# Stick-breaking heads with one function table for exponential and logarithm

### What is the reference?

```python
def stick_breaking_attention(q, k, v, q_norm_g, k_norm_g, out_g):
    ...
    for blk in range(seq // SB_BLOCK):
        ...
        logits = jnp.einsum('bhqd,bhkd->bhqk', qh[:, :, t0:t1], kh[:, :, :t1]) * scale
        mask = jnp.arange(t1)[None, :] < jnp.arange(t0, t1)[:, None]
        log_keep = jnp.where(mask, jax.nn.log_sigmoid(-logits), 0.0)
        log_between = lax.cumsum(log_keep, axis=3, reverse=True) - log_keep
        weight = jnp.where(mask, jnp.exp(jax.nn.log_sigmoid(logits) + log_between), 0.0)
        blocks.append(jnp.einsum('bhqk,bhkd->bhqd', weight, vh[:, :, :t1]))
```

### What does the change do?

A load of the table set that holds both Exp and Ln is issued ahead of the first head, and again behind the square root in the seventh. A function that is in the set in place is given no load of its own.

```diff
+            act.preload_act_table_set("natural_log_exp_and_others")
             softplus(0)
             for h in range(NH):
                 if h == NH - 2:
                     act.wait_ge(var_ready, NT)
                     act.activation(ystd, yvar, ACT.Sqrt, scale=1.0 / HD, bias=eps(1)).then_inc(std_ready, 1)
+                    act.preload_act_table_set("natural_log_exp_and_others")
                 if h + 1 < NH:
                     softplus(h + 1)
                 if h == NH - 2:
```

### Where does the old version spend its time?

One profiled execution on the slowest core, in us unless ns is written; L12 is line 12 of the kernel. 1 busy time (PEld: TensorE's weight loads), 2 busy tenths in 40 slices (PEclk: granted clock), 3 DMA queues, 4 the chain that ended last, 5 costly groups with the idle time before them and its releaser, 6 DMA issues.

```text
span 2577.3 us, 49404 instructions
## 1 busy us (share of the span) xinstructions
PE 2444.0 (95%) x20418; PEld 1423.1 (55%) x20418; DVE 1083.1 (42%) x2217; ACT 425.1 (16%) x856; POOL 204.4 (8%) x256
## 2 busy tenths in 40 slices
PE   5999999796999999999999999789999998999999
PEld 2444677653344444433333333476745677888888
DVE  5563545414333333333333333366246444555551
ACT  2411243412000000000000000011324301111100
POOL 0000000000111111111211111300000000000000
PEclk9999999897999999999999999789999999999999
DMA  7433000106999999999999999651031022322221
GB/s 278 162 116 113 2 2 1 68 1 249 414 421 421 421 422 421 421 421 422 421 421 420 421 421 399 213 182 66 16 115 34 33 98 66 97 68 66 90 68 55
DMA packets 143760, 550.47 MB, mean 214 GB/s; under 512 B 16936, under 2 KB 52852, under 8 KB 94256
## 3 DMA queue, kind: packets, MB, share of 16 engines
q1 hardware_dynamic: 127104, 515.22, 50.5%
q0 software_dynamic: 13984, 31.53, 3.5%
q10 hardware_dynamic: 2576, 2.36, 0.3%
HBM read 537.25 MB, written 16.78 MB: 215 GB/s over the span
## 4 chain that ended last, share of the span: by engine, by line
PE 91%; DVE 3%; ACT 2%; DMA 2%; issue 1%; POOL 1%; SPq 0%; POOLq 0%; DVEq 0%; ACTq 0%
PE psum L2728 26%; PE psum L2744 13%; PE psum L2312 12%; PE psum L3063 10%; PE psum L3092 5%; PE psum L2833 4%; PE psum L2964 2%; PE psum L2649 2%; PE psum L2801 2%; PE psum L2472 2%; PE psum L3033 2%; DMA ring<-in_ada_w 1%; PE psum L2591 1%; PE psum L2617 1%; PE psum L2918 1%
## 5 line engine op out<-in xcount | busy, mean ns | idle before, releaser
L2728 PE MATMUL psum<-ring,arena 128*32 128x512 f32 x6144 | 667.6, 594 | 10.0 <-DVE arena L1815 6.6
L2728 PEld LDWEIGHTS psum<-ring,arena 128*32 128x32 f32 x6144 | 196.7, 110 | 452.7 <-issue 452.1
L2744 PE MATMUL psum<-ring,arena 128*32 128x256 f32 x6144 | 338.4, 379 | 2.3 <-DVE arena L1849 2.1
L2744 PEld LDWEIGHTS psum<-ring,arena 128*32 128x32 f32 x6144 | 201.6, 110 | 146.3 <-issue 22.1
L1815 DVE STREAM_TRANSPOSE arena<-arena 128x768 f32<-128x768 f32 x33 | 32.3, 979 | 512.4 <-PE psum L2728 512.4
L2312 PE MATMUL psum<-hT,ring 128*128 128x512 f32 x496 | 225.1, 610 | 3.3 <-ACT hT L878 3.3
L808 POOL DMA_INDIRECT arena<-h_rows,small x102 | 108.0, 1059 | 1273.4 <-issue 666.6
L1066 ACT ACTIVATE arena<-arena 128x768 f32<-128x768 f32 x32 | 27.0, 843 | 822.9 <-DVE arena L1835 822.9
L2312 PEld LDWEIGHTS psum<-hT,ring 128*128 128x128 f32 x496 | 95.5, 196 | 120.9 <-issue 119.1
L3063 PE MATMUL psum<-ring 128*128 128x256 f32 x704 | 159.1, 379 | 0.5 <-ACT arena L864 0.5
L3063 PEld LDWEIGHTS psum<-ring 128*128 128x128 f32 x704 | 133.7, 190 | 19.1 <-ACT arena L864 0.9
(11 more groups left out here) (437 smaller groups left out, 2869.1 us busy)
## 6 DMA issues: line engine op xcount, KB each, us to landing
ring<-in_exp_w SPq DMA_DIRECT2D x384, 1024.0 KB, 12.7
ring<-in_w_in SPq DMA_DIRECT2D x15, 2048.0 KB, 7.8
ring<-in_ada_w SPq DMA_DIRECT2D x12, 2048.0 KB, 8.2
ring<-in_w_ffn_in SPq DMA_DIRECT2D x22, 1024.0 KB, 7.6
expert_rows<-arena POOLq DMA_DIRECT2D x128, 96.0 KB, 5.9
ring<-in_w_ffn_out SPq DMA_DIRECT2D x8, 1408.0 KB, 7.1
ring<-in_w_out SPq DMA_DIRECT2D x2, 2048.0 KB, 7.7
ring<-in_w_o SPq DMA_DIRECT2D x2, 2048.0 KB, 7.6
```

The costliest lines, as they stand in the source:

```text
L2728: ins = mm(bank[s][q * SG:(q + 1) * SG, :], XG[:, k, s * SG:(s + 1) * SG], w[:, q], start=(k == 0), stop=(k == KD - 1))
L2744: ins = mm(bank[3 + s // 2][q * SG:(q + 1) * SG, (s % 2) * 256:(s % 2 + 1) * 256], aT2k[:, s, k // 2, k % 2, :], w2_slot(k)[:, q * 256:(q ...
```

### How long did it take before?

| | before |
|---|---|
| median of three runs | 2580.38 us (2580.04 to 2586.54) |
| the profiled execution | 2579.08 us, its span 2577.3 us |
| busy share of the span: TensorE, VectorE, ScalarE | 95%, 42%, 16% |
| mean granted clock of TensorE | 0.969 |
| granted clock of TensorE, 375 to 398 us | 0.93 |
| granted clock of TensorE, 459 to 480 us | 1.00 |
| granted clock of TensorE, 480 to 492 us | 0.57 |
| granted clock of TensorE, 510 to 530 us | 0.67 |
| TensorE idle in 355 to 530 us, waiting for `weights` | 8.8 + 2.9 + 1.6 us |

### What was expected?

It took the heads as a loop through TensorE, VectorE and ScalarE, bounded by loads in the chain of waits: 6.4 + 2.6 = 9.0 us less, clock up to 4 us either way, giving 2571.3 us, from 2565 to 2577.

### What happened to the run time?

The edit saved 0.55% of the run time.

The changed kernel takes 2565.72 us (median of 8 runs, 2560.94 to 2573.04), the one before 2580.21 us (8 runs, 2578.71 to 2587.38). The ratio is 0.9945 with a 95% interval of 0.9928 to 0.9961, so 14.2 us less, 10 to 18.6. The profiled execution took 2565.81 us.

What follows compares the result with a forecast made beforehand.

Steps and rivals of the forecast that it cites:

- the loads ahead of the weights stand in TensorE's way, 5 x 1.28 = 6.4 us: Stick-breaking heads: five loads ahead of the weights' exponential start only after TensorE's values product, and TensorE stands still; 6.4 us.
- TensorE's waits for ScalarE's exponential, 8.8 us in five: Heads: waits total 8.8 us, longest 2.9, so taking 1.28 us from each leaves a rest; no other wait takes over.
- two loads more in the seventh head's chain are worth 2.6 us: Seventh head: loads ahead of exponential and logarithm are both in the chain, 2 x 1.28 = 2.6 us.
- the loads ahead of the logarithm in the other heads are hidden: Heads: the load ahead of the logarithm is mostly hidden, because TensorE works on the recurrence meanwhile.
- the new loads cost nothing: Load behind the root runs while ScalarE waits for the next logits; the one ahead of the heads falls in a wait.
- the clock may give or take up to 4 us either way: Granted clock 0.57 between 480 and 492 us; shorter waits may give a little back or shift its fall, up to 4 us.
- VectorE could stand close behind and halve the gain: Rival in the five waits: VectorE's masking or recurrence halves each 1.28 us, a clock drop costs 2; about 2577 us.
- everything behind the heads moves forward by the same amount: Behind the heads: all work depends on them and should move forward by the same amount, the sum of 9.0 us.

### Why was the prediction right in its cause and 5 us short?

- **That the loads ahead of the weights stand in TensorE's way, 5 x 1.28 = 6.4 us.** The five loads were the right ones, and one of them was mis-sized. In the second, fourth, sixth and seventh head the way through ScalarE became shorter by the whole load. In the fifth head TensorE had steps of the recurrence to do meanwhile and waited only 0.26 us for ScalarE, so that load gave 0.27 us. So these five gave 5.4 us, not 6.4.
- **That TensorE's waits for ScalarE's exponential, 8.8 us in five, show that each can lose 1.28 us.** This was a misreading, of a total for its parts. One by one the waits are 2.10, 2.09, 1.36, 0.26 and 2.94 us. The first belongs to the first head's weights, where no load stood in the way; it stayed at 2.10. The seventh head's, 2.85 us, is not among the five. And the fourth head's went from 1.36 only to 0.81, though its load was gone in full, because TensorE, at the higher clock, was done sooner and had begun to wait sooner.
- **That two loads more in the seventh head's chain are worth 2.6 us.** Right: from the last head's absolute value to the end of its logarithm it took 2.56 us less.
- **That the loads ahead of the logarithm in the other heads are hidden.** Right: with seven of them put back, it took 21.04 us from the seventh head's absolute value to the sixth head's weights, as without them, and ScalarE only idled 1.29 us less. The kernel took 2568.0 us with them.
- **That the new loads cost nothing.** Right: the one ahead of the heads ends 3.4 us ahead of the first logits, the one behind the root 1.05 us ahead of the next.
- **That the clock may give or take up to 4 us either way.** This is the step that failed: the term was left out of the sum as if it had no sign, and it was looked for in the wrong place. Where the clock was 0.57 before, ahead of the last head's logits, it is 0.56 after. It came back behind that, in the seventh head: twenty products took 4.37 us behind a wait of 3.29 us, and 2.34 us where the wait was 0.74, which makes 2.4 us in that stretch. In all four traces in which that wait was long (before the change; with only the load ahead of the heads; with TensorE's other waits filled; with other work of ScalarE in the place of the loads) the stretch took 16.7 to 16.8 us. In all four in which it was short it took 10.42 or 10.43. Over all the heads 5.4 of the 13.4 us in the two traces are put down to the clock, but the 3.0 us outside that stretch are less sure. The way from the fourth head's weights to the next absolute value, 5.48 us before and 4.00 after, took 4.00 us in three of the five traces without a load ahead of those weights, and 4.84 and 6.09 us in the other two. The first two heads took anything from 44.1 to 49.3 us over the eight traces, with the load or without.
- **That VectorE could stand close behind and halve the gain.** No such releaser showed up; TensorE's waits for VectorE in the stretch are 4.4 us in sum before and after.
- **That everything behind the heads moves forward by the same amount.** Right: the first expert starts 12.4 us earlier, and from there to the end it takes 1920.3 us against 1921.2.

The main cause of the measured 14.2 us is thus the table loads in the chain: six of 1.28 us and one that counted for 0.27 (8.0 us in the traces, 6.9 at equal clock over all runs). The rest, some 6 us (2 to 11 with the interval of the whole), is put down to a higher granted clock behind shorter waits; 2.4 us of it, in the seventh head, are shown. Each half alone, the load ahead of the heads or the one behind the root, gave 5.9 and 5.2 us. That the loads were paid for as waits was shown by putting other work of about their length back in the seventh head: 8.0 of the 14.2 us were gone again (6.4 of them are seen in that stretch of the trace), and the kernel took 2572.3 us.

What stays open is how much the clock gives over many executions. Useless products in three of TensorE's waits held the clock at 1.00 where it had been near 0.57, and the trace's heads were 4.9 us shorter. But the whole kernel gained only 0.5 us (3.1 less to 2.1 more), and the same products in the changed kernel moved it by as little, 14.7 us less than before against 14.2, though in its trace the first expert started 7.2 us earlier. That trace lost 7.1 us between the first expert and the end, where six of eight traces lie within 1.5 us of each other; it was not found why. The wait of 3.3 us in the seventh head and the shorter ones of the earlier heads were not filled.

### What carries over to other kernels?

Where two functions of ScalarE alternate in a chain with TensorE, look for a table set that holds both and ask for it by hand. Automatic placement here loaded two sets in turn in every head, though one set had both functions. The Trainium skill names this set in "ScalarE: Activation LUTs", section "Table sets: the hidden batching unit". Count a load at what TensorE's own wait behind it is, wait by wait and not by their sum, and check that each wait belongs to the load in question. Where a wait of some 3 us shrinks, as in the seventh head here, give it a clock term with a sign: work behind it may run at the upper level in place of the lower.

### What did the runs show of the hardware?

- A load cost 1.28 us in the stream and nothing beside it: Exp began 1.30 us behind the load's start (493.01 to 494.31 us). "ScalarE activation tables: per-element evaluation and per-set limits", section "What a function is on this engine" of the Trainium skill, states 1283 ns, and the trace agrees (mean 1283 ns).
- Exp and Ln cost the same from the common set as from their own: 457 against 458 ns a piece. The same section of the Trainium skill says that the instruction costs the same whichever table is read; the trace agrees.
- The clock fell for a stretch behind a wait of 3.3 to 3.4 us and did not behind one of at most 0.74, at the same place of the kernel, in four traces each. It made no difference whether ScalarE loaded tables or computed in that wait.
- A long wait is not the only thing that the clock falls behind: before the change it was at 0.55 from 433 to 436 us, and from 415 to 435 us TensorE stood still for 1.02 us in all.
- Executions of one kernel differ by 5 to 17 us, and in the kernels without the useless products the time follows the mean granted clock, 2.2 us for each 0.001. Without the clock beside each time, a change of 5 us takes many runs to see.
